# Attention rounds of two layers: another order of softmax, key selection and rotary swap

**Profiler page.** One profiled execution on the slowest core, in us unless ns is written; L12 is line 12 of the kernel. 1 busy time (PEld: TensorE's weight loads), 2 busy tenths in 40 slices (PEclk: granted clock), 3 DMA queues, 4 the chain that ended last, 5 costly groups with the idle time before them and its releaser, 6 DMA issues.

```text
span 1869.0 us, 23905 instructions
## 1 busy us (share of the span) xinstructions
PE 1798.6 (96%) x8412; PEld 1431.6 (77%) x8412; DVE 1034.7 (55%) x1895; ACT 914.7 (49%) x1558; POOL 636.7 (34%) x357
## 2 busy tenths in 40 slices
PE   7999997999999999899999999999998999999997
PEld 5777766888887767677888888887776788888885
DVE  6455545999998488843555554123335545555212
ACT  6565543888886344354544444222546444444321
POOL 2332233112111132242444444444442344444442
PEclk9999998999999999999999999999999999999999
DMA  7432314999997122221323233333332232323331
GB/s 291 136 114 78 136 56 143 355 384 385 387 381 308 51 68 79 68 80 56 111 92 102 91 101 96 94 103 108 117 104 63 71 98 92 102 91 98 93 103 66
DMA packets 70407, 259.55 MB, mean 139 GB/s; under 512 B 13595, under 2 KB 16795, under 8 KB 57896
## 3 DMA queue, kind: packets, MB, share of 16 engines
q1 hardware_dynamic: 65672, 250.97, 39.5%
q0 software_dynamic: 4640, 7.32, 1.1%
HBM read 247.52 MB, written 18.43 MB: 142 GB/s over the span
## 4 chain that ended last, share of the span: by engine, by line
PE 58%; DVE 3%; ACT 2%; issue 2%; POOL 1%; SPq 0%; DMA 0%; DVEq 0%; POOLq 0%; ACTq 0%
PE ps L207 18%; PE ps L209 17%; PE ps L208 17%; ACT prob L654 2%; PE ps L530 1%; PE ps L543 1%; PE ps L553 1%; DVE selb L1170 1%; DVE m L1169 1%; DVE prob L726 1%; POOL ring_wl L274 0%; DVE prob L711 0%; PE ps L576 0%; PE ps L1045 0%; DVE fo L2648 0%
## 5 line engine op out<-in xcount | busy, mean ns | idle before, releaser
L274 POOL TENSOR_TENSOR ring_wl<-ring_w,ring_wh 128x1024 fp32r<-128x1024 f32 (+1 forms) x227 | 539.4, 2378 | 925.8 <-ACT ring_wh L266 925.8
L207 PE MATMUL ps<-two_x_high,ring_wh 128*128 128x512 f32 x1064 | 421.1, 396 | 0.0
L209 PE MATMUL ps<-two_x_high,ring_wl 128*128 128x512 f32 x1064 | 415.0, 390 | 0.0
L208 PE MATMUL ps<-two_x_low,ring_wh 128*128 128x512 f32 x1064 | 414.8, 390 | 0.0
L266 ACT CAST ring_wh<-ring_w 128x1024 fp32r<-128x1024 f32 (+1 forms) x229 | 235.6, 1032 | 205.2 <-PE ps L209 204.4
L207 PEld LDWEIGHTS ps<-two_x_high,ring_wh 128*128 128x128 f32 x1064 | 200.1, 188 | 49.1 <-issue 7.1
L209 PEld LDWEIGHTS ps<-two_x_high,ring_wl 128*128 128x128 f32 x1064 | 200.1, 188 | 42.3
L208 PEld LDWEIGHTS ps<-two_x_low,ring_wh 128*128 128x128 f32 x1064 | 200.2, 188 | 41.8 <-issue 1.2
L926 ACT ACTIVATE acc<-ps,param 128x512 f32<-128x512 f32 x88 | 68.7, 781 | 171.6 <-DVE ps L946 171.6
L207 PE MATMUL ps<-hid_high,ring_wh 128*128 128x512 f32 x352 | 136.9, 389 | 0.0
L208 PE MATMUL ps<-hid_low,ring_wh 128*128 128x512 f32 x352 | 136.9, 389 | 0.0
(11 more groups left out here) (323 smaller groups left out, 3189.1 us busy)
## 6 DMA issues: line engine op xcount, KB each, us to landing
ring_w<-in_w_ff_up SPq DMA_DIRECT2D x88, 512.0 KB, 3.7
one_wg<-in_w_gate SPq DMA_DIRECT2D x32, 1024.0 KB, 7.2
one_wu<-in_w_up SPq DMA_DIRECT2D x32, 1024.0 KB, 7.3
one_wd<-in_w_down SPq DMA_DIRECT2D x32, 1024.0 KB, 7.9
ring_w<-in_w_ff_down SPq DMA_DIRECT2D x32, 448.0 KB, 3.3
ring_w<-in_w_da SPq DMA_DIRECT2D x24, 512.0 KB, 3.8
ring_w<-in_w_ff_down SPq DMA_DIRECT2D x16, 512.0 KB, 3.5
ring_w<-in_w_rel SPq DMA_DIRECT2D x12, 512.0 KB, 3.7
```

Of the source, the lines that this page charges most:

```text
L207: mm(out, wh, xh, start=start, stop=False)
L208: mm(out, wh, xl, start=False, stop=False)
L209: return mm(out, wl, xh, start=False, stop=stop)
L274: eng.tensor_tensor(self.low[s][:, 0:k, :], self.slab[s][:, 0:k, :], self.high[s][:, 0:k, :].bitcast(F32), ALU.subtract).then_inc(self.spl ...
```

**Timings so far.**

| what | before |
|---|---|
| time, median of 3 runs | 1873.13 us (1871.66 to 1874.11) |
| profiled execution, its own time | 1870.86 us |
| its span | 1869.0 us |
| TensorE (PE) busy | 1798.6 us, 96% |
| VectorE (DVE) busy | 1034.7 us, 55% |
| ScalarE (ACT) busy | 914.7 us, 49% |
| GpSimd (POOL) busy | 636.7 us, 34% |
| rel rounds' softmax | about 679 to 787 us |
| dsa rounds' softmax | about 792 to 875 us |
| sink rounds' softmax | about 1403 to 1457 us |

**Reference program.**

```python
def even_mixer(xn, ...):      # layer 0
    qa, ka = apply_rope(qa), apply_rope(ka)
    ya = dsa_sparse_attention(qa, ka, va, qi, ki, wi)          # "dsa": only the 128 keys of top score per query
    yb = chunked_relpos_attention(qb, kb, vb, rel_bias)        # "rel": bias by relative position
    return concatenate([ya, yb]) @ w_out

def odd_mixer(xn, ...):       # layer 1
    yc = forgetting_attention(qc, kc, vc, log_f)               # "forget": bias from cumulated log gates
    yd = sink_window_gqa(apply_rope(qd), apply_rope(kd), vd, sinks)   # "sink": window, 2 kv heads, sink in the sum
    return concatenate([yc, yd]) @ w_out

def apply_rope(t, cos, sin):  # t1, t2: halves of a head's 64 dimensions
    return concatenate([t1 * c - t2 * s, t2 * c + t1 * s], axis=-1)
# softmax in all four: p = softmax(q k^T * scale + bias or mask); out = p v
```

**Patch.** In `top_keys` the fixed share (four pairs of each of the three query tiles per round) becomes a list `TAKE`: part 0 stands ahead of the first normalising, part 2 (query tile 3, mostly) ahead of the output's low part; rounds 0 to 2 take 5, 5 and 4 pairs of tile 3, round 3 takes 2. In rotary rounds VectorE multiplies the projection by the sine from PSUM (`sine`), the result is swapped by DMA, and the swapped tile is added to the cosine product; ScalarE's raw copy and GpSimd's sine product go. In sink rounds the tiles go head by head, two of q's four swap transfers are issued by ScalarE, and the sink's exponentials are taken four columns at a time. Transposes wait for the tiles that they read. v's scaling moves from VectorE to ScalarE, behind the output's high part. GpSimd waits for all normalised tiles at the start of each round.

```diff
+BY_HEAD = [(qt, s) for s in range(2) for qt in (3, 2, 1, 0)]
+TAKE = [((2,), (1,) * 4, (2,) * 3 + (3,) * n) for n in (5, 5, 4)] + [((2,), (1,) * 4 + (2,) * 3, (3, 3))]
...
+    def swap_second(self, act, r):
+        sine, swapped = self.buf["sine"], self.buf["swapped"]
+        act.wait_ge(self.q_sine, r - 3)
+        act.wait_ge(self.q_ok, r)
+        for at, to in ((HD, HD + 32), (HD + 32, HD)):
+            act.dma_start(swapped[to:to + 32, 0, :], sine[at:at + 32, 0, :]).then_inc(self.q_swap, 16)
...
     def gpsimd
-            nc.gpsimd.tensor_tensor(buf["tmp2"][:, i, :], buf["swapped"][:, :], buf["sinr"][:, :], ALU.mult)
...
             for i in self.parts(r):
+                if i == 0:
+                    emit_wait(pool, self.normed, 8 * r)
                 ring.rest(pool, self.job(r, i) + 3)
-                if rope and i < 2:
-                    turn(r, i)
...
     def tensor: turn
-            for j in range(TT):
+            for j in self.blocks(kind, g):
+                pe.wait_ge(self.normed, 8 * (r - 1) + max(self.place(kind, (qt, g)) for qt in range(j, TT)))
                 if g:
-                    pe.wait_ge(self.copied, 8 * (r - 1) + j + 1)
+                    pe.wait_ge(self.copied, 8 * (r - 1) + TT - j)
...
     def tensor: values, sink
-                pe.wait_ge(self.copied, 8 * r)
-                for qt in range(TT):
+                for qt in (3, 2, 1, 0):
+                    pe.wait_ge(self.copied, 8 * (r - 1) + 4 + min(5 - qt, 4))
...
             if attend:
-                pe.wait_ge(self.normed, 8 * r)
                 turn(r, ka, 0)
...
     def scalar
             if attend:
-                exps(r, ka, ORDER if ka == "sink" else ORDER[:4])
-            if rope:
-                raw_out(r, 0)
+                exps(r, ka, BY_HEAD if ka == "sink" else ORDER[:4])
...
+            if go and self.kind(r) == "sink":
+                self.swap_second(act, r)
             if go:
                 ring.round(act, self.job(r, 0) + 3)
-            if rope and kv:
-                raw_out(r, 1)
...
                 nc.scalar.copy(buf["o_high"][:, self.chunk(r - 1), :], c.bank(7)).then_inc(self.o_high, 1)
+            if kv:
+                act.wait_ge(self.v_turned, r + 1)
+                for j in range(TT):
+                    ins = nc.scalar.activation(buf["v"][:, j, :], c.ps[:, 6, P * j:P * j + P], ACT.Identity,
+                                               bias=c.zero[:, 0:1], scale=self.norms.col[:, j:j + 1])
+                ins.then_inc(self.v_ok, 1)
...
     def vector
+        def sine(r, i):
+            ring.wait_used(dve, self.job(r, i))
+            nc.vector.scalar_tensor_tensor(out=buf["sine"][:, i, :], in0=c.bank(4 + i), scalar=-scale,
+                                           in1=buf["sinr"][:, :], op0=ALU.mult, op1=ALU.mult).then_inc(have, 1)
...
-                normalise(r, ka, ORDER[:4], 0)
+                if self.select and r < 5:
+                    self.select.top_keys(dve, r - 1, 0)
+                normalise(r, ka, first, 0)
                 if ka != "sink":
-                    shift(r, ka, ORDER[4:], 4)
-                if go and not rope:
-                    direct(r, 0)
-                normalise(r, ka, ORDER[4:], 1)
+                    shift(r, ka, second, 4)
+                if go:
+                    (sine if rope else direct)(r, 0)
+                normalise(r, ka, second, 1)
...
+            if rope:
+                cosine(r, 0)
             if self.select and 0 < r < 5:
-                self.select.top_keys(dve, r - 1, 0)
+                self.select.top_keys(dve, r - 1, 1)
...
+            if rope and kv:
+                sine(r, 1)
+                cosine(r, 1)
             if rope:
                 rotated(r, 0)
...
-                self.select.top_keys(dve, r - 1, 1)
-            if kv:
-                nc.vector.tensor_tensor(v[:, :, :], ...)
+                self.select.top_keys(dve, r - 1, 2)
             if attend:
                 dve.wait_ge(self.o_high, r)
                 nc.vector.tensor_tensor(buf["o_low"][:, at, :], ...)
-            if self.select and 0 < r < 5:
-                self.select.top_keys(dve, r - 1, 2)
```

More of the change, by code:

```diff
@@ L389, in __init__ @@
         self.buf, self.biases, self.nth, self.select = buf, biases, nth, select
-        names = ("b_in", "b_ok", "q_raw", "k_raw", "q_swap", "k_swap", "q_half", "k_half", "q_half2", "k_half2",
+        names = ("b_in", "b_ok", "q_sine", "k_sine", "q_swap", "k_swap", "q_half", "k_half",
                  "q_ok", "k_ok", "v_ok", "scored", "shifted", "expd", "inv_ok", "inv2_ok", "normed", "turned",
                  "copied", "pv_done", "o_high", "o_ok", "sink_ok", "v_copied", "v_turned", "rope_ok")
-        (self.b_in, self.b_ok, self.q_raw, self.k_raw, self.q_swap, self.k_swap, self.q_half, self.k_half,
-         self.q_half2, self.k_half2, self.q_ok, self.k_ok, self.v_ok, self.scored, self.shifted, self.expd,
+        (self.b_in, self.b_ok, self.q_sine, self.k_sine, self.q_swap, self.k_swap, self.q_half, self.k_half,
+         self.q_ok, self.k_ok, self.v_ok, self.scored, self.shifted, self.expd,
          self.inv_ok, self.inv2_ok, self.normed, self.turned, self.copied, self.pv_done, self.o_high, self.o_ok,
@@ L415, in chunk, with order, column, place @@
         return FIRST[self.kind(r)] + r % 4
+    @staticmethod
+    def order(kind):
+        return BY_HEAD if kind == "sink" else ORDER
+    @staticmethod
+    def column(kind, tile):
+        return BY_HEAD.index(tile) if kind == "sink" else COL[tile]
+    def place(self, kind, tile):
+        return self.order(kind).index(tile) + 1
+    @staticmethod
+    def blocks(kind, g):
+        return (0, 1, 2, 3) if g and kind != "sink" else (3, 2, 1, 0)
     @staticmethod
@@ L466, in swap @@
                     continue
-                raw, swapped = self.buf["raw"], self.buf["swapped"]
-                have, swap = ((self.q_raw, self.q_swap), (self.k_raw, self.k_swap))[i]
+                sine, swapped = self.buf["sine"], self.buf["swapped"]
+                have, ok, swap = ((self.q_sine, self.q_ok, self.q_swap), (self.k_sine, self.k_ok, self.k_swap))[i]
                 sp.wait_ge(have, r - 3)
-                emit_wait(sp, self.q_half2, r - 3 if i else r - 4)
-                emit_wait(sp, self.k_half2, self.kv(r) - 4)
-                for at in range(0, P, 32):
+                sp.wait_ge(ok, self.kv(r) if i else r)
+                for at in range(0, HD if self.kind(r) == "sink" and i == 0 else P, 32):
                     to = at + 32 if at % 64 == 0 else at - 32
-                    sp.dma_start(swapped[to:to + 32, :], raw[at:at + 32, i, :]).then_inc(swap, 16)
+                    sp.dma_start(swapped[to:to + 32, i, :], sine[at:at + 32, i, :]).then_inc(swap, 16)
+    def swap_second(self, act, r):
+        sine, swapped = self.buf["sine"], self.buf["swapped"]
+        act.wait_ge(self.q_sine, r - 3)
+        act.wait_ge(self.q_ok, r)
+        for at, to in ((HD, HD + 32), (HD + 32, HD)):
+            act.dma_start(swapped[to:to + 32, 0, :], sine[at:at + 32, 0, :]).then_inc(self.q_swap, 16)
     def sync(self, sp, before_bias=None):
@@ L500, in mask @@
                         nc.gpsimd.tensor_tensor(d, d, c.k("cband")[:, T - P:T], ALU.add).then_inc(self.b_ok, 1)
[L502 to L508, removed]
         for r in range(8):
-            rope = self.kind(r) in ROPE
             for i in self.parts(r):
+                if i == 0:
+                    emit_wait(pool, self.normed, 8 * r)
                 if i == 2:
@@ L515, in gpsimd @@
                 ring.rest(pool, self.job(r, i) + 3)
-                if rope and i < 2:
-                    turn(r, i)
     def tensor(self, pe, after_q=None, after_k=None, after_v=None, turned_v=None, before_scores=None):
         c, nc, ring, buf, x = self.c, self.c.nc, self.ring, self.buf, self.norms.x
-        qT, kT, vT, v, raw, prob, probT = (buf[n] for n in ("qT", "kT", "vT", "v", "raw", "prob", "probT"))
+        qT, kT, vT, v, prob, probT = (buf[n] for n in ("qT", "kT", "vT", "v", "prob", "probT"))
         o = (buf["o_high"], buf["o_low"])
@@ L644, in scalar @@
         c, nc, ring, buf = self.c, self.c.nc, self.ring, self.buf
-        nmax, total, esink, sink_u, raw, vT, probT = (
-            buf[n] for n in ("nmax", "total", "esink", "sink_u", "raw", "vT", "probT"))
+        nmax, total, esink, sink_u, vT, probT = (
+            buf[n] for n in ("nmax", "total", "esink", "sink_u", "vT", "probT"))
         def exps(r, kind, tiles):
             for qt, s in tiles:
[L650 to L653, removed]
+                i = self.column(kind, (qt, s))
+                act.wait_ge(self.shifted, 8 * (r - 1) + self.place(kind, (qt, s)))
+                if kind == "sink" and qt == 0:
+                    nc.scalar.activation(esink[:, i - 3:i + 1], nmax[:, i - 3:i + 1], ACT.Exp, bias=sink_u[:, s, 0:1])
```

(81 more changed lines are left out.)

**Estimate beforehand.** TensorE was taken to set the pace, with only its waits winnable: 11.4 us in rel rounds, 9.2 us in sink rounds. Gains of 12 us and 4 us made 16 us off 1873, so 1857 us was predicted, range 1850 to 1866.

**Effect.** The edit hardly moved the run time (-0.39%).

| what | before | changed |
|---|---|---|
| time, median | 1873.1 us (1871.7 to 1874.1) | 1865.08 us (1862.6 to 1869.4) |
| ratio | | 0.9961, 95% interval 0.9951 to 0.9972 |
| span of the profiled execution | 1869.0 us | 1863.2 us |

One of the ten executions of the kernel with all of selection as before took 3675 us, which counts in that kernel's median (1871.4 us without it) but not in its ratio.

A forecast was written before the change was run, and what follows sets the result against it.

The forecast's parts named there:

- the step from rel to dsa: Last rel round: TensorE's 5.5 us wait for the first shift falls to about 1 us; 4.5 us plus 3 us of clock.
- the sink rounds: TensorE's waits in the sink rounds: 1 us a round, 1 us in the last, half the clock's 1.7 us; 4 us won.
- the rel rounds: Earlier rel rounds: 4.5 of the 5.9 us that TensorE loses at the shift and the transposes are won.
- The dsa and forget rounds: Dsa and forget rounds: TensorE hardly waits there, so the gain is 0.
- GpSimd's wait for normalised tiles: GpSimd at each round's start: the wait changes little, as its split already began right behind those tiles; no size given.
- The rival that I named: Sine holds up second normalising, ScalarE's copies start 2 us later; each sink and rel round grows 1 us: 1880 us; slower 0.03.

**Why the prediction was wrong in size.**

The direction was right, and 1865.08 us lie in the range of 1850 to 1866, but only just. The sum was not right: 16 us were forecast and 8 us came. Two steps of the forecast failed, the step from rel to dsa (7.5 us forecast, 2.0 us came) and the sink rounds (4 us forecast, 1.2 us lost); that the range still holds the time is owed in part to the rel rounds, which gave 1.8 us more than their term.

The main cause of the measured gain is the new order of key selection on VectorE. The searches of the largest tile no longer stand behind the output's sums, for which VectorE had to wait idle, so it is done with them earlier and TensorE waits less for the next shift. With key selection alone put back as it was, and all else of the change kept, the kernel took 1871.7 us, 0.9995 of before (0.9985 to 1.0005): the three rel rounds were 1.7 us longer than in the changed kernel and the step to dsa 4.7 us. The rest of the change won 4.6 us in the rel rounds even then, and lost it again in the step to dsa (2.7 us longer than before) and in the sink rounds (3.1 us longer). Half of the forecast was missed because two other parts of the change made new waits.

- The rel rounds. The forecast said that TensorE's waits for the first shift and for normalised tiles would nearly vanish, for 4.5 us outside the last round. They did: the three rounds whose ends can be marked went from 81.4 to 75.1 us, 6.3 us. The term was small by 1.8 us. The listed waits start at TensorE's modelled end; its weight loads, which show the whole gap, stood idle 1.14 and 1.28 us at the two places in one round before, where 0.72 and 0.86 us were listed as waits. Which part gives how much can't be added up: with selection put back 4.6 of the 6.3 us stay, with the transposes waiting for all tiles again all of it stays, and v's scaling was not put back by itself.
- The step from rel to dsa. The forecast said that the 5.5 us wait would fall to 1 us and the 3 us of half clock would come back, 7.5 us. The wait for the shift did vanish, but 4.0 us for the rotated k took its place, and the granted clock fell to 0.50 behind it as before; the step became 2.0 us shorter. This step of the forecast failed, by 5.5 us: it counted VectorE's load in the round and overlooked the order within it. The sine of k, on which the swap, and so the first dsa scores, now depend, stood behind 9 us of selection, where ScalarE's raw copy had run beside it before. With k's two products ahead of the selection the kernel took 1861.1 us and the step was 3.3 us shorter; the wait was still 3.1 us, so 0.9 us came from the wait and the rest goes with the clock, which stayed at full speed. With the transposes made to wait for all tiles, TensorE came to this wait later, it was again 3.1 us, the clock stayed at full speed, and the step was as short, 27.8 us.
- The sink rounds. The forecast saw that ScalarE would issue two transfers and cast weights ahead of its copies, and still took 4 us of gain (its three parts, as written, even add up to 4.85 us). The four rounds became 1.2 us longer in the profile, so this term had the wrong sign and was off by 5.2 us. The copies of the transposes, not the rotated q, end last: the rotated q came early enough, but ScalarE waited for the sine and then spent 1.43 us on the two issues, so the copies began 10.8 us behind the scores, against 9.9 us before, and TensorE waited 2.9 us for them in one piece. With all transfers on SyncE's queue the four rounds took 56.0 instead of 61.3 us and the kernel 1858.6 us. The rival that I named, that the sine would hold up the second normalising, is not the cause: with the sine behind that normalising TensorE waited 10.4 us for the copies in three rounds instead of 8.6, and the kernel took 1866.6 us.
- The dsa and forget rounds: forecast 0, and all but the first and last of dsa stay at 24.67 us.
- GpSimd's wait for normalised tiles was forecast to change little. It was not tried by itself. In the changed kernel GpSimd's first subtraction in the last rel round starts at 764.71 us, 0.1 us behind the last normalised tile, and the normalising there takes 1.54 and 1.01 us, as before.

The terms were off by 1.8 us one way and by 5.5 and 5.2 us the other, which turns 16 us into 7.1 us in the profile. What the two edits gave back covers most of that: 5.3 us in the sink rounds with all transfers on SyncE's queue and 3.3 us in the step to dsa with k's sine first, each measured alone. The two were not tried together.

**What to carry to other kernels.**

Moving work into an engine's idle time pays only if what others wait for still comes first on that engine: order each engine's list by who waits, then fill the gaps. A second queue isn't free where the engine that issues also feeds the path: its wait for the data and its issue time stand ahead of everything behind them. A wait is worth more than its length where the clock falls behind it: here 0.9 us less of waiting went with a step 3.3 us shorter, as the clock stayed up.

**What the hardware showed that I had not expected.**

VectorE's additions with two inputs in SBUF stood still while GpSimd subtracted. With k's sine ahead of the selection, a 128x128 addition that takes 0.29 us elsewhere took 2.43 us, from 772.99 us until 0.14 us past the end of GpSimd's 2.35 us. In the changed kernel the addition of the rotated q took 2.67 to 2.72 us in three sink rounds; with all transfers on SyncE's queue, where GpSimd was done by then, it took 0.69 us. In three dsa rounds the two started within 0.02 us of each other; there the addition kept its 0.68 us and GpSimd's subtraction took 2.94 to 2.95 us. A copy of 128x2 in SBUF took 0.94 us beside such a subtraction and 0.16 us without. Maxima (0.42 to 0.43 us for 256 keys in either case) and operations with an input from PSUM kept their lengths. The Trainium skill, "SBUF — State Buffer", section "SBUF: two separate sides", describes an exclusive lock between the two engines, held for a whole instruction, which takes in VectorE operations with two SBUF inputs when GpSimd reads SBUF; the trace agrees, by these lengths.

Splitting four swap transfers over two queues shortened SyncE's issuing from 2.41 us for four to 1.15 us for two, while ScalarE's two took 1.43 us, and the copies behind them paid. The Trainium skill, "DMA: Bandwidth & Descriptors", section "Rules for kernel authors", says that spreading transfers over issuing engines only saves issue time; the trace agrees, with 1.15 us beside 2.41 us, and shows who pays for it.

The granted clock fell to 0.50 behind waits of 4.0, 5.4 and 5.5 us and stayed at 1.00 behind one of 3.1 us in the same place, but the length alone doesn't decide: of the three waits of 2.9 us in the changed kernel's sink rounds the first and the third were followed by 0.50 and the second was not.
